# Another order of the 32 experts of a mixture-of-experts pass in a decoder step

## The diff under test

It rewrites one table, from which GpSimd fills the seats before the router has finished. The forced first expert (rank 31) and the four small ones at seats 1 to 4 stay. The order of ranks by seat goes

```diff
-SEATING = ((0, 1, 1, 31), (1, 1, 4, 24), (5, 7, 4, 0), (8, 7, 4, 4), (10, 7, 3, 8), (6, 7, 4, 11), (9, 7, 3, 15), (7, 7, 4, 18),
-           (11, 7, 2, 22), (25, 1, 1, 28), (30, 1, 2, 29))
+SEATING = ((0, 1, 1, 31), (1, 1, 4, 24), (5, 1, 2, 22), (7, 3, 8, 0), (9, 3, 7, 8), (8, 3, 7, 15), (29, 1, 3, 28))
```

## The computation

```python
# a decoder layer: gated DeltaNet + short conv mixer, then a channel mixer with top-4-of-32 experts
# N = 256 prompt + 64 sample tokens = 320, D = D_EXPERT = 1024, float32, one layer
def moe_ffn(xf, w_router, b_router, w_gate, b_gate, w_up, b_up, w_down, b_down):
    logits = xf @ w_router + b_router
    top_val, top_idx = lax.top_k(logits, 4)
    top_w = jax.nn.softmax(top_val, axis=-1)
    ...                                     # the tokens sorted by expert
    def expert_block(args):
        xb, e = args
        gate = jnp.minimum(xb @ w_gate[e] + b_gate[e], 7.0)
        up = jnp.clip(xb @ w_up[e] + b_up[e], -7.0, 7.0)
        glu = gate * jax.nn.sigmoid(1.702 * gate)
        return ((up + 1.0) * glu) @ w_down[e] + b_down[e]
    ...                                     # y[token] += weight * row, over its 4 experts
```

## Baseline

| | |
|---|---|
| time, median of 3 runs | 1691.54 us (1690.79 to 1693.17) |
| the profiled execution | 1693.79 us; its span 1692.0 us |
| TensorE busy | 1524.2 us (90%) |
| VectorE busy | 750.6 us (44%) |
| ScalarE busy | 377.6 us (22%) |
| GpSimd busy | 181.4 us (11%) |
| granted TensorE clock, mean | 0.957 |
| read from memory | 487.45 MB, 292 GB/s over the span |
| transfers of expert weights | 3 x 128 of 1024 KB, 14.8 to 15.6 us from issue to landing |

### Profiler output for the unedited kernel

The page is one execution under the profiler, slowest core; times in us unless marked ns, Lnnn a source line. Parts: engine busy times, 40 slices in busy tenths (PEclk is TensorE's granted clock), DMA queues, the critical chain, the costliest instruction groups (busy, mean ns, idle before and its releaser), DMA issues.

```text
span 1692.0 us, 27361 instructions
## 1 busy us (share of the span) xinstructions
PE 1524.2 (90%) x10131; PEld 878.8 (52%) x10132; DVE 750.6 (44%) x1515; ACT 377.6 (22%) x765; POOL 181.4 (11%) x288
## 2 busy tenths in 40 slices
PE   5999999998899999678899999999999899888996
PEld 3676786964566776445544444334343434334344
DVE  2466343346430011645624536345363554535446
ACT  2354122120412000222311212112121221212113
POOL 2011211301004100144800000000000000000000
PEclk8999999999799999789999999999999999999998
DMA  9419216231185342199998999999999999999994
GB/s 337 157 65 283 100 50 219 81 112 50 50 262 208 114 176 108 54 397 404 422 422 329 422 374 422 422 422 422 390 423 422 422 421 422 422 422 422 422 422 200
DMA packets 115090, 494.69 MB, mean 292 GB/s; under 512 B 9947, under 2 KB 27548, under 8 KB 65831
## 3 DMA queue, kind: packets, MB, share of 16 engines
q1 hardware_dynamic: 113426, 493.64, 73.7%
q10 hardware_dynamic: 1608, 0.28, 0.1%
HBM read 487.45 MB, written 6.43 MB: 292 GB/s over the span
## 4 chain that ended last, share of the span: by engine, by line
PE 39%; DMA 7%; DVE 6%; issue 3%; POOL 2%; ACT 2%; DVEq 1%; ACTq 0%; SPq 0%
PE ps_moe L2118 26%; PE ps_moe L2095 5%; DMA ext<-in_w_gate 5%; PE ps_moe L1701 2%; DMA ring<-in_w_down 2%; DVE hid L2349 2%; PE ps_moe L2178 2%; POOL xs L1863 1%; PE ps_moe L2138 1%; POOL matrix L1874 1%; DVE yrow_b L2317 1%; PE ps_moe L2064 1%; DVE hid L2352 1%; PE ps_moe L2134 1%; PE ps_moe L2169 1%
## 5 line engine op out<-in xcount | busy, mean ns | idle before, releaser
L776 PE MATMUL ps_mix<-hT,ring 128*128 128x320 f32 x896 | 263.3, 446 | 9.7 <-DVE ring L1330 5.6
L776 PEld LDWEIGHTS ps_mix<-hT,ring 128*128 128x128 f32 x896 | 170.3, 195 | 89.3 <-issue 20.3
L2118 PE MATMUL ps_moe<-ring,hT_moe 128*64 128x512 f32 x672 | 151.9, 610 | 3.1 <-ACT hT_moe L2034 3.1
L2118 PE MATMUL ps_moe<-ext,xg 128*64 128x512 f32 x672 | 148.5, 599 | 4.2 <-issue 3.1
L2118 PE MATMUL ps_moe<-ring,xg 128*64 128x512 f32 x672 | 147.1, 594 | 0.0
L2349 DVE TENSOR_SCALAR hid<-ps_moe 128x256 f32<-128x256 f32 (+1 forms) x96 | 48.7, 507 | 149.9 <-PE ps_moe L2064 110.9
L2118 PEld LDWEIGHTS ps_moe<-ring,hT_moe 128*64 128x64 f32 x672 | 54.3, 141 | 93.1 <-issue 92.7
L2118 PEld LDWEIGHTS ps_moe<-ext,xg 128*64 128x64 f32 x672 | 48.1, 138 | 94.8 <-issue 92.9
L2326 DVE TENSOR_TENSOR work<-work,ps_moe 128x640 f32<-128x640 f32 x124 | 96.0, 814 | 1.0
L2095 PE MATMUL ps_moe<-ring,hT_moe 128*32 128x256 f32 x1216 | 76.9, 398 | 21.6 <-DMA ring<-in_w_down 12.4
L2118 PEld LDWEIGHTS ps_moe<-ring,xg 128*64 128x64 f32 x672 | 47.0, 137 | 91.1 <-issue 91.1
(11 more groups left out here) (424 smaller groups left out, 2172.6 us busy)
## 6 DMA issues: line engine op xcount, KB each, us to landing
ext<-in_w_gate SPq DMA_DIRECT2D x128, 1024.0 KB, 15.0
ring<-in_w_up SPq DMA_DIRECT2D x128, 1024.0 KB, 15.6
ring<-in_w_down SPq DMA_DIRECT2D x128, 1024.0 KB, 14.8
ring<-in_w_in SPq DMA_DIRECT2D x18, 2048.0 KB, 7.9
ring<-in_w_ada SPq DMA_DIRECT2D x12, 2048.0 KB, 8.5
ext<-in_state_gdn_rec SPq DMA_DIRECT2D x8, 512.0 KB, 7.4
out_rec_sample<-ext SPq DMA_DIRECT2D x8, 512.0 KB, 6.0
ring<-in_w_branch_b SPq DMA_DIRECT2D x2, 2048.0 KB, 8.2
```

What stands on the lines that cost most here:

```text
L776: last = nc.tensor.matmul(out, ring[:, place(i), k, P * j:P * j + P], rhs[:, k, :], start=k == 0, stop=k == NC - 1)
L2118: ends = [nc.tensor.matmul(ps[MID * a:MID * a + MID, bank + blk, :], lhs(blk, c), w[:, k, HALF * a:HALF * a + HALF], start=c == 0 and not ...
```

## Measured

The kernel now needs 0.64% more time.

With the changed order the kernel took 1701.51 us, the median of 6 runs (1700.04 to 1708.43), against 1691.88 us for the kernel before (6 runs, 1685.25 to 1694.61). The ratio is 1.0064, 95% interval 1.0042 to 1.0086: 9.6 us slower by the medians. It had been forecast at 1705 us.

What follows compares the result with a forecast made beforehand. The prediction took the expert loop to be bound by the weight stream, stalling when TensorE is late at large experts. 1691.5 - 17.3 removed + 32.3 added = 1706.5 us; it took 1705 us, range 1699 to 1711.

Steps and rivals of the forecast that it cites:

- What bounds the loop: the stream of weights: Expert loop: memory gives 422 GB/s from slice 17 on except in three slices, stalling when TensorE is late at large experts.
- Lateness beyond 2.2 us is lost: Start of large experts: about 2.2 us of TensorE's lateness pass free, the rest is lost for good.
- Removed: the 17.3 us of old stalls: Expert loop: small experts at seats 5 and 6 clear the lateness by seat 7; old losses of 17.3 us disappear.
- Added: five groups at 96.4 us, 32.3 us lost: Seats 7 to 21: five large, small, middle groups each add 6.9 us of lateness, 34.5 us, of which 2.2 pass free.
- The remaining groups keep pace and the end is set by the last transfer, so nothing comes back: Seats 22 to 31: only large and small experts, which keep pace; the last transfer sets the end, nothing is regained.
- The way to the other side, a group in about 91 us: Seats 7 to 21: large behind middle overlaps well, only 5 us lost, 1679 us; faster by over 0.2% had chance 0.03.

Runs made afterwards that it cites:

- The regular seats alone: Groups of large, small, middle expert in fixed rotation from seat 5, without the two small experts ahead, against the kernel before: 1712.82 us, ratio 1.0140.

## Looking back

### Why the prediction came out right, and one of its terms too large

The loop visits 32 experts, each at its seat; large ones have more than 64 tokens, middle ones 33 to 64, small ones fewer, and all have the same 12 MB of weights. The main cause: in the changed order TensorE, not the weights, sets the pace from the first large expert (seat 7) on, because large and middle experts lie more densely there. A large, a small and a middle expert take 95.6 us on TensorE (90.2 us busy, 5.4 us in short waits, most of them for VectorE), while their weights need 89.5 us, and there is room for the weights of one expert only, so the stream stops when TensorE is late. After the change five such groups stand behind each other, and the slices of the profile below 422 GB/s cost 27.7 us against 17.3 us before. With the second block of every large expert left out, the stream held 421 to 423 GB/s to the end of the weights and both orders took about the same, 1670.9 us (changed) and 1674.2 us (before).

- **What bounds the loop: the stream of weights, except where TensorE is late at a large expert.** Right. The span less the stream's loss is 1669 to 1675 us with all six orders of seats that were run in full, and 945 to 949 us when it is counted from the same gathering product ahead of the large experts, which begins at 721.5 to 727.0 us. The single loss was 17.3 us in the order of before, 27.7 in the changed one, 21.5 and 39.5 with either part of the change alone, 28.1 and 30.2 in the two other arrangements of the middle experts. The reading of 422 GB/s from slice 17 on, except in three slices, passed over slices 17 and 18, which were at 397 and 404 GB/s before; they were at 400 and 407 after, so this left the difference alone.
- **Lateness beyond 2.2 us is lost.** Right in kind, slightly small: 30.6 us of lateness at seat 22 against 27.7 us lost leave about 3 us that passed free. The 2.2 us lay near the lower of two readings before the change, 2.9 (12.2 late, 9.3 lost) and 2.0 us (6.8 late, 4.8 lost). The rule is a rough one: for three other orders it had given 18, 39.7 and 26 us of loss, and 21.5, 39.5 and 30.2 us were measured.
- **Removed: the 17.3 us of old stalls.** Right as a term of the whole sum, since the whole order from seat 5 is new, but it must not be read as what the two small experts ahead bring. Put there alone, with the rest in the order of before, they left the time unchanged (1695.5 us beside 1693.7 us): the first stalls, 14.1 us, went, but 21.5 us were lost later, where 3.2 us had been. The regular seats alone, without the small ones ahead, took 1712.8 us beside 1692.5 us. The parts don't add up (1.8 and 20 us against 9.6 us together), because both act on one sum of lateness, as far as the measured losses tell: a small expert is worth something wherever TensorE is late, and nothing where it already waits for weights.
- **Added: five groups at 96.4 us, 32.3 us lost.** This is the step that was too large. The 96.4 us were chosen between 97.0 and 95.3 us, whose mean is 96.2: one group at a granted clock of 0.96 and one at 0.98. Of the five groups after the change two ran at 0.96 and three at 0.98; they took 95.6 us on average, 0.8 us less each, 4.0 us in all, and with the 0.7 us or so more that pass free that is the difference between 32.3 and 27.7 us. The forecast was 13.5 us slower, and 9.6 us were measured.
- **The remaining groups keep pace and the end is set by the last transfer, so nothing comes back.** Right: large, small, small took 87.0 and 88.6 us, and the chain ends in a wait of 26.56 us for a piece of w_down, as before the change in one of 16.86 us.
- **The way to the other side, a group in about 91 us.** It didn't come: the shortest of the five took 94.7 us. The order inside the group doesn't help either: with the middle expert directly behind the large one it took 95.1 us on average and the kernel 1701.7 us; one group of those five took 93.5 us, the only one at a granted clock of 1.00. Nor did spreading the middle experts over seven groups: 1701.9 us.

The time before the experts was 4.6 us shorter in the profiled execution after the change, with the same instructions, and it hides about half of the stream's loss in the spans. It lies in the mixers, which the change doesn't touch: their product L776 took 263.3 us before and 258.7 us after, with a granted clock of 0.91 and 0.96 from 340 to 460 us. What stays open is why the clock differs there from one execution to the next.

The Trainium skill, in Perfetto Trace Analysis, section Optimization Strategy, says that a kernel whose most contended engine changes over time may gain from interleaving those stretches. This case's runs agree: small experts, bound by their transfers, pay the debt of large ones, and when two of them were taken away from between the large ones, the stalls there rose from 3.2 to 21.5 us.

### What to carry to other kernels

Where jobs of different size share one prefetch buffer, add up for each candidate order how late the compute engine is against the stream, from its first heavy job on: carry it over, floor it at zero, and count as lost what exceeds the slack of the buffer. Count the engine's short waits for other engines as its time; here they are 5.4 of 95.6 us. Check the sum against the measured losses, as it was off by up to 4 us here. Light jobs are then worth placing between heavy ones; put ahead of the first heavy job they only pay what the engine is late there. Pricing one half of a reordering by the stalls that it removes misses where they turn up again.

### What the runs showed of the hardware

From slice 19 on the stream of weights held 422 GB/s, within 1 GB/s in most slices, wherever TensorE was not late, in all kernels. The Trainium skill, in HBM Reference, section Specifications (TRN2), gives a core that streams alone about 425 GB/s; the trace agrees.

In the kernel after, the same 64 matmul records of a large expert's last product took 13.95 us in some experts and up to 16.33 us in others. Two of them in the kernel after, at seat 16 and seat 19, in windows (start:end, length, TensorE busy, granted clock, DMA share, GB/s):

```profile
1217.50:1220.00 2.50, 2.02 (x12) 1.00 1.02 426
1220.00:1222.90 2.90, 1.87 (x8) 0.66 0.99 412
1222.90:1226.00 3.10, 3.09 (x8) 0.50 0.70 291
1226.00:1229.00 3.00, 3.00 (x12) 0.71 0.00 0
1229.00:1232.00 3.00, 3.00 (x16) 1.00 0.65 199
```

```profile
1313.80:1318.80 5.00, 3.30 (x18) 1.00 1.01 419
1318.80:1322.00 3.20, 3.15 (x16) 1.00 1.01 422
```

At seat 16 the clock fell to half, the 1.2 GHz level, within a stretch (1217.5 to 1222.9 us) in which TensorE was busy for 3.89 of 5.4 us; its single idle times there were under a microsecond, most of them waits for VectorE's hidden rows. At seat 19 it was busy for 3.30 of 5.0 us and the clock stayed at 2.4 GHz. So the clock fell amid short gaps in one place and not in a nearly equal one; what decides is not shown here. It cost 16.33 - 13.95 = 2.4 us at seat 16. From 1226 to 1229 us no weights moved at all: SyncE, which asks for the pieces, issued one at 1217.93 us and the next at 1228.97 us, and waited for TensorE's product in between. The length of a group goes with its granted clock: 94.7 to 95.3 us at 0.98 and 96.3 to 97.0 us at 0.96 for groups of a large, a small and a middle expert, before and after the change, and 93.5 us at 1.00 for two groups of large, middle, small. The Trainium skill, in TensorE: Matmul & The Clock Gate, section What's actually happening, describes the same two levels, set by how busy the array has been.
